# Six U slots and eight V slots in a ring of fourteen gather buffers

### Which function is being tuned?

```python
def peer(xblocks, w_q, sub_keys_1, sub_keys_2, expert_u, expert_v):
    def block(xb):
        ...
        top, sel = lax.top_k(cand, PEER_TOPK)
        idx = jnp.take_along_axis(cidx, sel, axis=-1)
        g = jax.nn.softmax(top.astype(jnp.float32), axis=-1).astype(xb.dtype)
        u = jnp.take(expert_u, idx, axis=0)
        a = jax.nn.gelu(jnp.einsum('thkd,td->thk', u, xb), approximate=False)
        ve = jnp.take(expert_v, idx, axis=0)
        return jnp.einsum('thk,thkd->td', g * a, ve)
```

### Which lines change?

The slot at index 13 goes from the U list to the end of the V list, so U rows turn over six slots and V rows eight. The staging buffer `po[4]` stays in the same memory under its new name, and the first use of that slot by a gather, now the eighth V row instead of the seventh U row, takes over the wait for its stores. The semaphores per slot follow the two counts.

```diff
-NU = 7
-NV = 7
-U_AT = [0, 1, 2, 3, 4, 5, 13]
-V_AT = [6, 7, 8, 9, 10, 11, 12]
+NU = 6
+NV = 8
+U_AT = [0, 1, 2, 3, 4, 5]
+V_AT = [6, 7, 8, 9, 10, 11, 12, 13]
...
-        po += [ring[:, U_AT[6], 0:512]] + [ring[:, V_AT[4], 0:512]] + [a[:, h * 512:h * 512 + 512] for a in (ring[:, V_AT[5], :], ring[:, V_AT[6], :]) for h in range(2)]
+        po += [ring[:, V_AT[7], 0:512]] + [ring[:, V_AT[4], 0:512]] + [a[:, h * 512:h * 512 + 512] for a in (ring[:, V_AT[5], :], ring[:, V_AT[6], :]) for h in range(2)]
...
                 if n >= NU:
                     pool.wait_ge(u_free, n - NU + 1)
                 elif n == 4:
                     pool.wait_ge(query_ready, 3)
-                elif n == 6:
-                    pool.wait_ge(proj_out[4], stored(4, len(UNITS)))
...
                 if n >= NV:
                     pool.wait_ge(v_free, n - NV + 1)
-                elif n >= NV - 3:
-                    for b in {NV - 3: (5,), NV - 2: (6, 7), NV - 1: (8, 9)}[n]:
+                elif n >= NV - 4:
+                    for b in {NV - 4: (5,), NV - 3: (6, 7), NV - 2: (8, 9), NV - 1: (4,)}[n]:
                         pool.wait_ge(proj_out[b], stored(b, len(UNITS)))
```

### What did one profiled run look like?

How to read it: one execution, slowest core, us unless ns; L and a number is a source line. 1 busy time by engine, 2 the same in 40 slices (tenths; PEclk the granted TensorE clock), 3 DMA queues, 4 the chain that set the end, 5 groups by cost and what they waited for, 6 DMA issues and landing times.

```text
span 3102.3 us, 42358 instructions
## 1 busy us (share of the span) xinstructions
PE 2137.9 (69%) x15147; PEld 1042.5 (34%) x15147; DVE 2159.8 (70%) x5579; ACT 537.1 (17%) x1060; POOL 1993.6 (64%) x2128
## 2 busy tenths in 40 slices
PE   8997785677567977876876766577567754575444
PEld 4563352234223632323543332235123321221001
DVE  1248777876787666667778867877687777777764
ACT  2212112211121221122112111211111111211001
POOL 0035777777767666565667776777676776767775
PEclk9996785578666999996776885678557775566555
DMA  6379999999999999999999999999999999999998
GB/s 248 129 262 407 409 393 409 409 409 407 409 395 410 401 405 402 397 404 365 376 406 392 408 407 409 408 397 409 408 409 385 409 408 399 407 384 410 409 408 324
DMA packets 348956, 1197.59 MB, mean 386 GB/s; under 512 B 37761, under 2 KB 54409, under 8 KB 346953
## 3 DMA queue, kind: packets, MB, share of 16 engines
q0 software_dynamic: 304128, 1107.43, 90.4%
q1 hardware_dynamic: 44616, 87.45, 7.6%
HBM read 1180.69 MB, written 14.15 MB: 385 GB/s over the span
## 4 chain that ended last, share of the span: by engine, by line
DMA 36%; PE 28%; POOL 13%; DVE 12%; issue 7%; DVEq 4%; ACT 0%; SPq 0%; ACTq 0%; POOLq 0%
DMA ring<-in_peer_u_dram,idx 19%; DMA ring<-in_peer_v_dram,idx 14%; POOL ring L595 7%; POOL ring L584 6%; DVE ring L1264 6%; PE mx L1555 5%; PE acc L1656 4%; PE acc L1347 4%; PE mx L1537 3%; PE mx L1371 2%; DVEq L1137 2%; PE h2p L1609 1%; PE acc L1334 1%; PE mx L1493 1%; DVE xt L1227 1%
## 5 line engine op out<-in xcount | busy, mean ns | idle before, releaser
L1264 DVE SCALAR_TENSOR_TENSOR ring<-ring,h2p 128x1024 f32<-128x1024 f32 x1056 | 1278.6, 1216 | 532.2 <-DMA ring<-in_peer_u_dram,idx 470.6
L1656 PE MATMUL acc<-ring,wk 128*32 128x256 f32 x8448 | 892.5, 518 | 864.8 <-DMA ring<-in_peer_v_dram,idx 764.1
L584 POOL DMA_INDIRECT ring<-in_peer_u_dram,idx x1056 | 998.1, 945 | 590.0 <-issue 246.6
L595 POOL DMA_INDIRECT ring<-in_peer_v_dram,idx x1056 | 993.7, 941 | 502.4 <-issue 248.4
L1656 PEld LDWEIGHTS acc<-ring,wk 128*32 128x32 f32 x8448 | 218.7, 127 | 1472.1 <-DMA ring<-in_peer_v_dram,idx 1073.4
L1555 PE MATMUL mx<-reg,weights 128*128 128x128 f32 x1792 | 249.2, 297 | 5.8 <-issue 5.8
L1555 PEld LDWEIGHTS mx<-reg,weights 128*128 128x128 f32 x1792 | 228.0, 207 | 54.9 <-issue 54.9
L823 ACT ACTIVATE gl<-dots 128x16 f32<-128x16 f32 x66 | 14.2, 216 | 733.8 <-DVEq L1267 733.7
L1537 PE MATMUL mx<-weights,reg 128*128 128x512 f32 (+1 forms) x256 | 138.2, 667 | 0.9 <-DVEq L1238 0.9
L1371 PE MATMUL mx<-weights 128*128 128x512 f32 (+1 forms) x288 | 131.2, 601 | 0.0
L1609 PE MATMUL h2p<-ch,ident 32*32 32x512 f32 x528 | 84.4, 764 | 18.1 <-DVEq L1267 17.7
(11 more groups left out here) (305 smaller groups left out, 2411.1 us busy)
## 6 DMA issues: line engine op xcount, KB each, us to landing
ring<-in_peer_u_dram,idx POOLq DMA_INDIRECT x1056
ring<-in_peer_v_dram,idx POOLq DMA_INDIRECT x1056
weights<-in_peer_w_q_dram SPq DMA_DIRECT2D x7, 2048.0 KB, 11.7
weights<-in_w_in_dram SPq DMA_DIRECT2D x5, 2048.0 KB, 18.6
weights<-in_w_in_dram SPq DMA_DIRECT2D x10, 1024.0 KB, 12.5
ring<-in_peer_w_q_dram SPq DMA_DIRECT2D x8, 1024.0 KB, 6.0
xt<-in_x_prompt_dram SPq DMA_DIRECT2D x8, 512.0 KB
ring<-in_w_out_dram SPq DMA_DIRECT2D x2, 2048.0 KB, 14.2
```

Of the source, the lines that this page charges most:

```text
L584: pool.indirect_dma_start(ring[:, U_AT[n % NU], :], None, u_d, bass.IndirectOffsetOnAxis(ap=idx[:, g % 4, k:k + 1], axis=0)).then_inc(u_in ...
L595: pool.indirect_dma_start(ring[:, V_AT[n % NV], :], None, v_d, bass.IndirectOffsetOnAxis(ap=idx[:, g % 4, k:k + 1], axis=0)).then_inc(v_in ...
L1264: V.scalar_tensor_tensor(ring[:, U_AT[n % NU], :], ring[:, U_AT[n % NU], :], 1.0, h2p[:, :], ALU.mult, ALU.mult, accum_out=dots[:, (g + 1) ...
L1656: last = T.matmul(sums[g // 2 % 2][j * SUB:(j + 1) * SUB, :], wk[:, n // FEW % 5, n % FEW, :], ring[:, V_AT[n % NV], j * QD:(j + 1) * QD], ...
```

### How long did it take before?

| Quantity | Value |
|---|---|
| Time, median of 3 runs | 3108.05 us (3104.46 to 3109.79) |
| Profiled execution: time, span | 3104.04 us, 3102.3 us |
| Granted TensorE clock, mean | 0.733 |
| TensorE matmul busy | 2137.9 us (69%) |
| VectorE busy | 2159.8 us (70%) |
| ScalarE busy | 537.1 us (17%) |
| GpSimd busy | 1993.6 us (64%) |
| Share of 16 DMA engines' span, gather queue | 90.4%, 1107.43 MB |
| One gather issue on GpSimd, U / V | 945 / 941 ns, 1,056 of each |
| One VectorE product on a U row | 1216 ns |
| One TensorE matmul on a quarter of a V row | 518 ns |

### What happened to the run time?

New time over old: 1.0014, so close to no change.

With six U slots and eight V slots the kernel took 3110.04 us (median of 40 runs, 3105.54 to 3115.86); the kernel before, in 40 runs beside them, took 3105.06 us (3102.48 to 3109.92). The ratio is 1.0014, 95% interval 1.0009 to 1.0019: about 5 us slower by the medians, small but clear of the noise, and still inside 0.2%.

A forecast was written before the change was run, and what follows sets the result against it. DMA engines were taken to set the time, with about 46 us of shortfalls as the ceiling. From 3108 us, 15 us recovered behind V less 6 us given back for U, 9 us net, gave 3099 us, range 3080 to 3119.

The forecast's parts named there:

- the DMA engines set the time: From about 230 us on, DMA engines are busy nine tenths or more, moving about 409 GB/s; time is won in dips.
- an eighth V slot does away with the long waits for V slots: At TensorE's stops for weights, an eighth V slot lets GpSimd go one more pair, about 2.6 us, further.
- 46 us of lost throughput: Shortfalls below 409 GB/s over slices 4 to 39, about 46 us, the ceiling for keeping the gather queue filled.
- two thirds, 31 us: Share of the 46 us put behind V slots, because V waits are two thirds of GpSimd's waits beyond the issue gap.
- The 15 us term: Gain from the eighth V slot: half of the 31 us behind V taken as recovered.
- the 6 us term: Loss from the U ring: 6 us given back for U waits that grow with six slots.
- V's longer waits: GpSimd's waits beyond the issue gap: roughly 150 us for V slots, 77 us for U slots.
- The strongest way to the other side: Losing a U slot doubles the 1396 to 1551 us shortfall of about 15 us, nothing won elsewhere: 3123 us.
- the worst dip: The stretch from 1396 to 1551 us, where VectorE held GpSimd longer than TensorE, 26.9 against 19.7 us.
- Start and tail at nothing: No time change at the start, where a projection-store wait moves to a V row, or the tail, paced by transfers.

### Why was the prediction wrong?

It said 3099 us, from 3108 us in the first three runs, and gave 0.45 to faster by over 0.2%. Measured over 40 runs each, the kernel went from 3105.06 to 3110.04 us, ratio 1.0014 (1.0009 to 1.0019). The range (3080 to 3119) holds the time; the direction is wrong.

**Main cause.** The lost U slot made the kernel slower, and the added V slot gave nothing back that these runs can tell. With the U slot taken away alone (six U, seven V) the kernel took 3109.44 us, ratio 1.0013 (1.0004 to 1.0022), the same as with the V slot added; from the two intervals an estimate for the V slot is nothing, give or take 3 us. GpSimd issues U and V gathers from one program, in turn, and stands at the first slot that isn't free. When VectorE stops consuming U rows, six slots are full one pair of gathers sooner than seven; GpSimd then also issues no V gather, whatever V slots are free, and the DMA queue runs short. At 2309 us the same 4.8 us between two of VectorE's products held GpSimd 3.10 us instead of 1.48, and the next 10 us moved 306 GB/s instead of 409. Where a stop for a V slot went away, the next slice gave as much back (409 instead of 385); the loss is what is left over all the dips. How much of the loss comes from the V gathers held back, and how much from fewer U rows ahead of VectorE, no run separates: with each V gather issued one place earlier in GpSimd's program, six U and eight V slots still took 3109.68 us. TensorE's clock is not the cause of the 5 us: its mean is 0.731 over the runs with the change and 0.732 over 23 runs of the kernel before.

**Right: the DMA engines set the time, and dips below 409 GB/s are what can be won or lost.** The shortfalls of slices 4 to 39 (of the span's 40) grew from 46.5 to 53.6 us; with 1.7 us less at the end this is the whole 5.3 us between the two profiled spans.

**Right: an eighth V slot does away with the long waits for V slots.** GpSimd's waits on TensorE fell from 231.1 to 54.7 us. But most of the fall was not the V slot's doing: with the U slot taken away alone they fell to 98.5 us.

**Wrong, the step that turned the direction: of 46 us of lost throughput two thirds, 31 us, were put down to V slots, half of that, 15 us, was taken as recovered, and 6 us was given back for U.** It shared out the lost time by which ring GpSimd had waited for, as if a wait taken from one ring were time gained. The two rings alternate in one program, and GpSimd can issue little faster than the DMA engines move: one gather takes it 1.25 us (0.94 us and a gap of 0.31), and its 512 KB take 1.28 us at 409 GB/s. What one ring no longer holds, the other does: the holds beyond the issue gap were 150 us for V and 77 for U, and became 9 and 236. The 15 us term measured nothing, within about 3 us, and the 6 us term stands alone at about 4 to 5 us. The Trainium skill, page "DMA: Bandwidth & Descriptors", section "Anatomy of one DMA — SWDGE (gpsimd) path", says that a semaphore wait happens on the issuing sequencer and the DMA engines only consume their queues. The trace agrees: at 1454.8 us GpSimd stood 5.56 us for a U slot and issued no V gather behind it.

**Wrong by omission: V's longer waits were read as a sign that a slot is worth more there.** V is not the looser ring, but either costs when it is cut: with seven U and six V the kernel took 3112.1 us (ratio 1.0025), with eight U and six V 3112.41 us (1.0020), with five U and nine V 3122.31 us (1.0056). Of the splits tried, seven and seven is the fastest.

**The strongest way to the other side, that a lost U slot doubles the worst dip's shortfall, had the right sign and too large a size.** From 1396 to 1551 us VectorE held GpSimd 42.0 instead of 26.9 us. The shortfall of the two slices did not double; it went from 77 to 94 GB/s-slices, 3.2 us, while a stop for a V slot went away in the same stretch. Up to 2.3 us of the growth is not the ring's: eight of TensorE's matmuls ahead of VectorE's stop took 5.95 us after the change and 3.68 before, at a granted clock that began at 0.50 instead of 1.00.

**Start and tail at nothing** was right to 2 us: the first three slices moved as much as before (within 1%), and the last slice was 1.7 us fuller.

**Left open.** Why six U and eight V slots, with each V gather issued one place earlier and the eighth V slot in use five times as often, leave the time at 3109.68 us isn't told by the number of gathers in flight: 4.4 on average there, 4.7 with the change, but 5.0 with seven U and six V, which is slower than both. The trace shows only where the gain went: TensorE waited 150 us less for V rows, but 80 us longer for the weights, and VectorE 27 us longer for U rows. A fifteenth slot, to see what eight V slots are worth beside seven U slots, was not tried.

### What carries over to other kernels?

When one engine issues the gathers of two rings in a fixed order, count them as one queue: the first full ring stops both. A slot moved from one to the other can be hoped to gain only if the ring that gives it hardly ever stops the issuer; here both rings did (245 and 261 waits), and a move either way lost. Before moving a slot, take one away from each ring alone: here both made the kernel slower (1.0013 and 1.0025), and neither move won. Judge such a change by GB/s over all the dips and not by the sum of the issuer's waits, which here only changed its owner. And before a single dip is put down to the change, compare the granted clock there. The Trainium skill, page "DMA: Bandwidth & Descriptors", section "Issuing engine by pattern", gives indirect transfers to GpSimd; no run here tried another issuer, so the shared order stood.

### What did the runs show that was not expected?

GpSimd's pace is nearly that of the DMA engines: 1.25 us a gather against 1.28 us. After the 3.10 us stop at 2309 us the gathers in flight came back from 1.0 to 3.6 in 10 us, while the DMA engines moved 306 GB/s; at 409 GB/s GpSimd gains only about 0.03 us a gather. That stops which follow one another therefore add up is argued, not shown.

Some dips belong to one ring. In the eight profiled executions, slice 30 moved 401 to 409 GB/s in the four kernels with seven or eight U slots and 388 to 395 in the four with six or five; slice 31 moved 383 to 393 in the first four and 400 to 409 in the others.

The mean number of gathers in flight (issued less landed, by the packets of the gather queue, 304,128 / 2,112 = 144 to a gather) does not rank the kernels: 5.3 before, 4.7 after, 5.0 with seven U and six V at 1.0025, 4.4 with six U and eight V and each V gather one place earlier at 1.0013. That its size at the few stops decides, and not its mean, is a reading that no run tested.
